# Later and smaller kernel banks, powers moved to GpSimd, and an output pair begun ahead of the gate product

### Which function is being tuned?

```python
proj = jnp.dot(h, p["w_in"])                              # h: RMSNorm + adaLN of x
pool_out = _pool_mixer(proj[..., :D_POOL], p["pool_w"], p["pool_scale"], rows)
ssm_out, finals = _ssm_mixer(proj[..., D_POOL:], p, h0)   # scan, gelu, y * sigmoid(y @ w_glu)
mix = jnp.dot(jnp.concatenate([pool_out, ssm_out], axis=-1), p["w_out"])
x = x + g1 * mix.astype(x.dtype)
h = _rmsnorm(x, p["norm_mlp"]) * (1 + sc2) + sh2
f = jnp.square(jax.nn.relu(jnp.dot(h, p["w_mlp1"])))
x = x + g2 * jnp.dot(f, p["w_mlp2"]).astype(x.dtype)
```

### What was edited?

- The last three squarings of the scan powers go from VectorE, ahead of the pooling windows, to GpSimd.
- The kernel banks come after groups 22, 25, 28 and behind the last group, not after groups 2, 5 and 22 (two). The tile of banks 0 and 1 is spread as one, banks 2 and 3 each by itself; bank 3's tile takes the place of the first, and waits until that is spread. The skip term is one product for four groups, and the product of the middle columns is made once, not for each direction.
- The ada units 14 to 19 are loaded ahead of the spreads; the stream's order is changed to match. Only units 20 and 21 are loaded behind them.
- The gate's weights are split into high and low before the states are added, the low part by GpSimd after its scan, into buffers of their own. The Gelu table is loaded before the states are taken.
- The pooled half of the first output pair stands ahead of the gate product; three keep-clock products are dropped there, and the others read another tile.

```diff
-ADA_STATES = {8: 6, 28: 7}
+ADA_STATES = {8: 6}
+KERNELS_AT = (N_SHARED - 1, N_SHARED + 2, N_SHARED + 5)
...
-    def spread_kernels(eng, half, positions):
-
+    def spread_kernels(eng, part):
+
+        tile, first, n, made = ((K01, 0, 16, 8), (KK[2], 16, 8, 12), (KK[3], 24, 8, 16))[part]
         eng.wait_ge(s.pl, WINDOWS)
         eng.wait_ge(s.pl_ctx, 1)
-        eng.wait_ge(s.kk, 8 * (half + 1))
+        eng.wait_ge(s.kk, made)
...
+        for n in range(FIRST_ADA3 + 2, FIRST_ADA3 + 6):
+            load_unit(n)
+        sp.wait_ge(s.pl, WINDOWS)
         sp.dma_start(PWS[:].rearrange("p i d -> p (i d)"), pool_w[:]).then_inc(s.pw_in, 16)
-        for n in (18, 19):
-            load_unit(n)
-        spread_kernels(sp, 0, range(L))
-        for n in (16, 17):
-            sp.wait_ge(s.loc, 16 * L)
-            load_unit(n)
-        spread_kernels(sp, 1, range(L))
+        for part in range(3):
+            spread_kernels(sp, part)
...
@@ GpSimd
+        for i in range(3, 6):
+            a, b = AR[i][:], AI[i][:, 1]
+            gp.wait_ge(s.a_pow, 1)
+            then(GP.tensor_tensor(AR[i + 1][:], a, a, ALU.mult))
...
+        gp.wait_ge(s.loc0, 16 * L)
         gp.wait_ge(s.loc, 16 * 2 * L)
         GP.memset(HF[:, 0:G * 2 * 19].rearrange("p (g r) -> p g r", r=19)[:, :, 2], 0.0).then_inc(s.hf_pad, 1)
+        split_lo(W_GLU)
@@ ScalarE
         def kernels_out(b):
             act.wait_ge(s.kk_mm, b + 1)
+            if b == 3:
+                act.wait_ge(s.loc0, 16 * L)
...
-        ada_out(8)
-        ada_out(9)
+        kernels_out(3)
+        for h in range(7, 10):
+            ada_out(h)
         act.wait_ge(s.pm_mm, 1)
...
+        split_hi(W_GLU)
+        preload(ACT.Gelu_apprx_tanh)
         act.wait_ge(s.hf_pad, 1)
         act.wait_ge(s.scan_g, 1)
         act.wait_ge(s.scan, 1)
         own_states(0, lambda out, src: S.activation(out, src, ACT.Copy).then_inc(s.hf, 1))
-        split_hi(W_GLU)
-        split_hi(W_GLU + 1)
-        preload(ACT.Gelu_apprx_tanh)
+        split_hi(W_OUT)
+        split_hi(W_OUT + 1)
         act.wait_ge(s.y2_mm, 1)
@@ VectorE
-        for i in range(3, 6):
-            squared_power(i, i == 5)
@@ TensorE
             if n == CTX_AT:
                 ctx_projection()
-                kernel_bank(0)
             if n == CTX_AT + 3:
-                kernel_bank(1)
                 ctx_means()
-            if n == N_SHARED - 1:
-                kernel_bank(2)
-                kernel_bank(3)
+            if n in KERNELS_AT:
+                kernel_bank(KERNELS_AT.index(n))
...
+        kernel_bank(3)
         states_taken(pe, G)
         ada_turn(6)
-        ada_turn(7)
-        for h in range(8, 10):
+        for h in range(7, 10):
             ada_half(h)
             ada_turn(h)
...
         last.then_inc(s.yt_mm, 1)
-        keep_clock(3)
...
+        pe.wait_ge(s.mix_lo, 4)
+        out_products(PAIR_OUT, 0, KB // 2)
         pe.wait_ge(s.y_lo, 1)
         for n in range(PAIR_GLU, PAIR_OUT):
```

More of the change, by code:

```diff
@@ L126, in build @@
     HLL = [at(f"w_lo{i}", [P, UNIT], R_A + (16 * i + 8) * KBYTE, F32R) for i in range(HL_RING)]
+    GLH, GLL = (at(f"w_glu_{n}", [P, UNIT], R_C + 13824 + 8 * KBYTE * i, F32R) for i, n in enumerate(("hi", "lo")))
     WIH = at("w_in_hi", [P, KB, HALF], R_B, F32R)
@@ L131, in build @@
     UF = UFT[:, 0:G * UCOLS].rearrange("p (g u) -> p g u", u=UCOLS)
-    B_BWD = at("b_bwd", [P, 2, G, SP], R_B + 22272)
+    BFW = [at(f"b_{n}", [P, 2, G, SP], R_B + 22272 + 4096 * i) for i, n in enumerate(("fwd", "bwd"))]
     PL = at("pooled", [P, 4, OWN], R_B + 22272 + 8192)
@@ L137, in build @@
     WT = at("to_state", [P, G, 2, P], R_C)
-    KK = [at(f"kernels{i}", [SP, G // 2, 15, SP], o) for i, o in enumerate((R_E, R_C + 10 * KBYTE))]
+    K01 = at("kernels01", [SP, G // 2, 15, SP], R_C + 9 * KBYTE)
+    KK = [K01[:, 0:8], K01[:, 8:16]] + [at(f"kernels{b}", [SP, G // 4, 15, SP], R_C + 9 * KBYTE + 7680 * (b % 3))[:] for b in (2, 3)]
     TB = at("to_state_t", [P, G, 2, L, SP], R_D)
@@ L164, in build @@
     WS = [at(f"win_cols{i}", [P, NEAR, NR], R_F + 1536 * (i + 1)) for i in range(2)]
-    WR = [at(f"win_rows{i}", [P, L, 2 * NR], o) for i, o in enumerate((R_B + 22272 + 6144, R_F + 4608))]
+    WR = [at("win_rows1", [P, L, 2 * NR], R_F + 4608)]
     IC = at("inv_count_sb", [P, WINDOWS, L, NR], R_F + 6656)
@@ L193, in build @@
     RSB = at("rstd_near", [P, 3, L, NR], base[0] - 2048)
+    PWS = at("pool_w_sb", [P, 4, P], base[0] - 2048)
     PFR = small("pow_from", [P, 2, G, L])
@@ L203, in build @@
     B1 = small("b_bar", [P, 2, G, SP])
-    BFW = [B1, B_BWD]
-    DS, DD = small("d_skip", [SP, G]), small("d_diag", [SP, G, SP])
+    DS, DD = small("d_skip", [SP, G]), at("d_diag", [SP, G, 2, SP], R_A)
     SQ = small("square", [P, KB, P])
@@ L213, in build @@
     SUM = [at(f"gemm_sum{i}", [P, 2, OWN], o_sq + 2304 + 1152 * i) for i in range(2)]
-    PWS = at("pool_w_sb", [P, 4, P], R_B + 22272 + 4096)
+    WR.insert(0, at("win_rows0", [P, L, 2 * NR], o_sq))
     ZC = at("z_near_ctx", [P, KB, CTX_NEAR], o_sq + 6720)
@@ L228, in build @@
              "pj_mm", "p2", "pp_mm", "pp", "ctx_mm", "ctx_pp", "ctx_pool_mm", "pl", "pl_ctx",  "ut_mm", "uf", "uf_wrap", "pc_in", "uc_mm", "u_ctx", "s_mm", "s_ev", "s_evb",
-             "a_pow", "fold_g", "scan", "scan_g", "fin", "fin_g", "fin_out", "hf", "hf_b", "hf_pad", "bfw", "dd", "kk_mm", "kk", "loc", "loc_mm", "preloaded", "y2_mm", "y2", "yt_mm", "yt",
+             "a_pow", "high_pow", "fold_g", "scan", "scan_g", "fin", "fin_g", "fin_out", "hf", "hf_b", "hf_pad", "bfw", "dd", "kk_mm", "kk", "loc0", "loc", "loc_mm", "preloaded", "y2_mm", "y2", "yt_mm", "yt",
              "y_hi", "y_lo", "pm_mm", "mix_hi", "mix_lo", "g_mm", "g_lot", "g_sum", "sig", "glu", "x1", "x1_sq", "n2_mm", "root2", "rinv2",
@@ L247, in ada_index @@
     def ada_index(n):
-        if FIRST_ADA3 + 2 <= n < FIRST_ADA3 + 6:
-            return n if n < FIRST_ADA3 + 4 else n - 4
         return n if n < FIRST_POOL else n - 2 if n < FIRST_GLU else n - 10
     def ada_unit_of(u):
-        if FIRST_ADA3 <= u < FIRST_ADA3 + 4:
-            return u + 4 if u < FIRST_ADA3 + 2 else u
         return u if u < FIRST_POOL else u + 2 if u < 20 else u + 10
@@ L269, in split_bufs, with lo_made @@
             return tuple(b[:, 4 * (w % 2):4 * (w % 2) + 4, :].rearrange("p k f -> p (k f)") for b in (WIH, WIL))
-        i = (w - W_GLU + 1) % HL_RING
+        if w == W_GLU:
+            return GLH[:], GLL[:]
+        i = (w - W_GLU) % HL_RING
         return HLH[i][:], HLL[i][:]
+    def lo_made(eng, w):
+        if w == W_GLU:
+            eng.wait_ge(s.w_lo_g, w + 1)
+        else:
+            eng.wait_ge(s.w_lo_v, w if w > W_GLU else w + 1)
     PAIR_GLU, PAIR_OUT, PAIR_UP, PAIR_DOWN, PAIRS = 0, 2, 6, 22, 26
@@ L349, in chunk_rows @@
             eng.dma_start(PC[:, :, j, :], P2C[j:P:L, :].rearrange("q (g c) -> q g c", g=G)).then_inc(s.pc_in, 16)
-    def spread_kernels(eng, half, positions):
+    def spread_kernels(eng, part):
+        tile, first, n, made = ((K01, 0, 16, 8), (KK[2], 16, 8, 12), (KK[3], 24, 8, 16))[part]
         eng.wait_ge(s.pl, WINDOWS)
         eng.wait_ge(s.pl_ctx, 1)
-        eng.wait_ge(s.kk, 8 * (half + 1))
-        kv = KK[half][:].rearrange("p g e c -> p g (e c)")
-        for j in positions:
-            eng.dma_start(LOC[j * SP:(j + 1) * SP, 16 * half:16 * half + 16, :], kv[:, :, (L - 1 - j) * SP:(L - 1 - j) * SP + P]).then_inc(s.loc, 16)
+        eng.wait_ge(s.kk, made)
+        kv = tile[:].rearrange("p g e c -> p g (e c)")
+        for j in range(L):
+            eng.dma_start(LOC[j * SP:(j + 1) * SP, first:first + n, :], kv[:, :, (L - 1 - j) * SP:(L - 1 - j) * SP + P]).then_inc(s.loc if part else s.loc0, 16)
     def first_super(eng, gs, tmps, post, settled):
@@ L514, in load_unit @@
                 else:
-                    sp.wait_ge(s.w_lo_v, weight_of(m) + 1)
+                    lo_made(sp, weight_of(m))
             sp.dma_start(RAW[n % RING][:], stream[n]).then_inc(unit_in[n % RING], 16)
@@ L604, in split_lo @@
             hi, lo = split_bufs(w)
-            c = slice(LO_DVE, UNIT)
+            c = slice(LO_DVE if w < W_GLU else 0, UNIT)
             GP.tensor_tensor(lo[:, c], raw_of(w)[:, c], hi[:, c].bitcast(F32), ALU.subtract).then_inc(s.w_lo_g, 1)
@@ L621, in _ @@
         scaled(2)
[L622 to L625, removed]
         gp.wait_ge(s.pow_ready, 1)
@@ L635, in _ @@
                 from_im(q + t - 7 if t > 6 else q)
+        for q in range(6, 8):
+            from_im(q)
+        for i in range(3, 6):
+            a, b = AR[i][:], AI[i][:, 1]
+            gp.wait_ge(s.a_pow, 1)
+            then(GP.tensor_tensor(AR[i + 1][:], a, a, ALU.mult))
+            then(GP.tensor_tensor(AI[i + 1][:, 0], b, b, ALU.mult))
+            then(GP.tensor_tensor(AR[i + 1][:], AR[i + 1][:], AI[i + 1][:, 0], ALU.subtract))
+            then(GP.tensor_tensor(AI[i + 1][:, 1], a, b, ALU.mult))
```

(88 more changed lines are left out.)

### What did one profiled run look like?

The page is one execution under the profiler, slowest core; times in us unless marked ns, Lnnn a source line. Parts: engine busy times, 40 slices in busy tenths (PEclk is TensorE's granted clock), DMA queues, the critical chain, the costliest instruction groups (busy, mean ns, idle before and its releaser), DMA issues. The chain is left out here.

```text
span 424.3 us, 8459 instructions; the slowest of 8 cores (410.5 to 424.3 us)
## 1 busy us (share of the span) xinstructions
PE 337.4 (80%) x3442; PEld 298.0 (70%) x3442; DVE 314.9 (74%) x595; ACT 186.3 (44%) x315; POOL 135.7 (32%) x169
## 2 busy tenths in 40 slices
PE   1244968988979988937709899769999998999992
PEld 1133734876767867926607589659999998999992
DVE  4849864999996995793299858853988986757724
ACT  4024334544413425605701779324667665455421
POOL 0009457999703600999984000000000000000000
PEclk9996979999998998966865999868999999999997
DMA  7999487454200200765489555796777778678201
GB/s 181 307 326 344 149 245 251 131 174 167 77 2 9 66 2 4 217 82 201 61 224 316 202 193 175 273 286 226 276 244 276 281 248 290 209 260 293 99 2 56
DMA packets 21318, 78.75 MB, mean 186 GB/s; under 512 B 6688, under 2 KB 10912, under 8 KB 12960
## 3 DMA queue, kind: packets, MB, share of 16 engines
q1 hardware_dynamic: 20528, 78.07, 57.7%
q10 hardware_dynamic: 752, 0.15, 0.2%
HBM read 75.23 MB, written 0.62 MB: 179 GB/s over the span
## 5 line engine op out<-in xcount | busy, mean ns | idle before, releaser
L1093 DVE TENSOR_TENSOR w_lo<-raw,w_hi 128x2048 fp32r<-128x2048 f32 x37 | 84.7, 2291 | 27.8 <-ACT w_hi L727 27.8
L727 ACT ACTIVATE w_hi<-raw 128x2048 fp32r<-128x2048 f32 x37 | 70.6, 1910 | 20.6 <-PE psum L1603 20.5
L1336 PE MATMUL psum<-raw,cond 128*32 128x128 f32 x768 | 32.7, 334 | 43.0 <-DMA raw<-stream 27.5
L1602 PE MATMUL psum<-h_mlp,w_hi 128*128 128x288 f32 x256 | 66.4, 354 | 0.0
L1602 PE MATMUL psum<-hidden,w_hi 128*128 128x288 f32 x256 | 63.5, 342 | 1.4 <-DVE hidden L1283 1.4
L1603 PE MATMUL psum<-h_mlp,w_lo 128*128 128x144 f32 x256 | 60.2, 235 | 0.0
L1336 PEld LDWEIGHTS psum<-raw,cond 128*32 128x32 f32 x768 | 26.3, 134 | 47.4 <-issue 26.8
L1603 PE MATMUL psum<-hidden,w_lo 128*128 128x144 f32 x256 | 58.8, 230 | 0.0
L1603 PEld LDWEIGHTS psum<-h_mlp,w_lo 128*128 128x128 f32 x256 | 51.2, 200 | 0.0
L1602 PEld LDWEIGHTS psum<-h_mlp,w_hi 128*128 128x128 f32 x256 | 50.3, 197 | 0.4 <-issue 0.4
L1602 PEld LDWEIGHTS psum<-hidden,w_hi 128*128 128x128 f32 x256 | 48.3, 188 | 1.6 <-DVE hidden L1283 1.6
(11 more groups left out here) (291 smaller groups left out, 713.8 us busy)
## 6 DMA issues: line engine op xcount, KB each, us to landing
raw<-stream SPq DMA_DIRECT2D x63, 1024.0 KB, 6.3
x<-x_tiles SPq DMA_DIRECT2D x9, 512.0 KB, 11.1
raw_in<-w_in_ssm SPq DMA_DIRECT2D x2, 1024.0 KB, 22.2
local<-kernels SPq DMA_DIRECT2D x16, 128.0 KB, 6.1
x_own_sb<-x_own SPq DMA_DIRECT2D x1, 576.0 KB, 6.2
y_out<-h_mlp_full SPq DMA_DIRECT2D x2, 288.0 KB, 2.1
b_raw<-b_in SPq DMA_DIRECT2D x1, 512.0 KB, 25.9
c_signed<-c_in SPq DMA_DIRECT2D x1, 512.0 KB, 16.7
```

Source lines behind the costliest of these rows:

```text
L727: S.activation(split_bufs(w)[0], raw_of(w)[:], ACT.Copy).then_inc(s.w_hi, 1)
L1093: tt(lo[:, c], raw_of(w)[:, c], hi[:, c].bitcast(F32), ALU.subtract).then_inc(s.w_lo_v, 1)
L1336: last = mm(ada_rows(h)[32 * t:32 * t + 32, :], CV[:, 4 * kh + k, :], RAW[n % RING][:, k * 512 + t * P:k * 512 + (t + 1) * P], start=(kh = ...
L1602: mm(o[:, 0:HL], hi[:, c], rows[:, k, :], start=(first and k == k0), stop=(last and k == k1 - 1), skip_group_check=True)
```

### How fast was the old version?

| | |
|---|---|
| time, median of 3 runs | 426.14 us (425.02 to 429.47) |
| the profiled execution's own time | 426.13 us |
| span of the slowest core (core 2) | 424.3 us |
| spans of all cores | 410.5 to 424.3 us |
| TensorE busy | 337.4 us (80%) |
| VectorE busy | 314.9 us (74%) |
| ScalarE busy | 186.3 us (44%) |
| GpSimd busy | 135.7 us (32%) |

### What was predicted before the run?

Chains across engines were taken to bound 137 to 242 us, meeting where TensorE adds the states, with the spread as new limit. States 12 us sooner, Gelu table 1.5, output half 1 to 2: 426 less 15 is 411 us, range 403 to 419.

### What happened to the run time?

Run time went down by 2.3%.

| | before | after |
|---|---|---|
| time, median of 4 runs | 426.3 us (425.02 to 429.47) | 415.89 us (415.41 to 416.47) |
| profiled execution | 426.13 us | 415.99 us |
| span of its slowest core | 424.3 us (core 2) | 414.2 us (core 7) |
| mean of the spans of its 8 cores | 418.2 us | 409.1 us |

The ratio is 0.9766 (95% interval 0.974 to 0.9793), 10.4 us less. The time is that of the slowest of eight cores, whose spans lie from 400.1 to 414.2 us in the same execution. What a part of the program is worth is therefore better seen in means over the cores. Executions in which half of the cores ran some per cent longer at a lower granted clock stand in none of the figures.

The account below looks back on a forecast made before the run.

Parts of the forecast that it names:

- The windows 5 us sooner: Front of the stretch: 8 us of power products leave VectorE, so the pooling windows start some 5 us earlier.
- The spread as the new limit: Kernel-tile spreading starts near 180, issue ends near 202 instead of 213.3, then some 23 us until the states are added.
- 12 us sooner: Where TensorE adds the carried states into y: near 224 us instead of about 236.9.
- the forecast's reason: Two kernel banks leave the first groups; group products no longer meet the slow spread, in which TensorE stood still 7.3 us.
- The scans as having room: GpSimd's fold ends near 217 and VectorE's second scan half near 216, ahead of adding the states near 224.
- The end of the stretch: Behind the states' addition: Gelu table already loaded, 1.5 us; first output half replaces idle products, 1 to 2 us.

### Why was the prediction right in the time, and where its steps were wrong?

The prediction gave 411 us with a range of 403 to 419. Measured were 415.9 us, ratio 0.9766 (0.974 to 0.9793). The figures below that are not times of a kernel are means over the eight cores, where nothing else is said.

**The main cause is at the front of the stretch: the pooling windows start 5.4 us sooner, and TensorE keeps its full clock over the first groups.** Before, VectorE made three squarings ahead of the windows, 8 us long, while GpSimd made its last two tables. The change moved both away from there. With both put back and all else as changed, the kernel took 424.9 us, ratio 0.9994 (0.9961 to 1.0028) to the kernel before. Almost all of the gain was gone, in the mean of the cores 8.5 us of 9.1. The other way round, with only the old order of the banks and spreads put back, 6.4 of the 9.1 us stayed.

**The windows 5 us sooner: right in size, wrong in its reason, and so partly luck.** The prediction named the squarings moved off VectorE. With only these put back the kernel took 415.5 us, and the mean of the cores rose by 0.7 us, because each of the eighteen steps then took 0.19 us, 4 us in all, which nearly fit into the 3.5 us that VectorE waits there for TensorE's first window product. In the kernel before, five of them took 0.93 to 1.15 us beside GpSimd's operations. So moving the tables into GpSimd's idle time is alone worth nearly all of it. The tables' move was part of the change and was overlooked. Whether the squarings' move alone would do as well was not tried. Of the 5.4 us only 3.9 reach the fourth group, as two window steps now take 1.09 and 1.03 us, not 0.36 and 0.29, beside GpSimd's two operations for the diagonal of the skip term.
The Trainium skill, "SBUF — State Buffer", section "SBUF: two separate sides", says that VectorE operations in a 2-port mode and GpSimd operations exclude each other on a shared pair of ports for a whole instruction, and so do VectorE operations with two SBUF inputs against GpSimd operations that read SBUF. By that rule short VectorE operations beside long GpSimd ones take about the length of the latter; the trace agrees, with 0.93 to 1.15 us against 0.19.

**The clock: missing from the prediction.** The fourth group needs VectorE's copies, which come behind the windows. In the kernel before, with a kernel bank ahead of it, TensorE waited 1.6 to 2.6 us there, and the twelve products behind the wait took 3.2 to 3.4 us on seven of eight cores. In the changed kernel it waits 0.6 to 2.4 us and they take 1.82 on all eight, at a granted clock of 1.00 from 152 to 170 us. With the banks moved back and the windows late, TensorE waited 5.1 us (3.7 on one core), the products took 3.44 us on six cores, and the granted clock of core 7 was 0.50 from 161 to 167 us, the level of 1.2 GHz. In that kernel the first spread came nearly 9 us later than in the changed kernel: 4.7 are the later fourth group and 4.2 the slower run after it. From the fourth group to the spread it is 25.8 us on each core at a clock of 1.00, 27.6 to 27.7 at 0.91, and 30.2 to 31.0 at 0.72 or 0.73. With the windows late, the rest of the change was worth 0.6 us in the mean of the cores.
The Trainium skill, "TensorE: Matmul & The Clock Gate", section "Part 1: The HAM clock gate", says that an idle TensorE falls back to 1.2 GHz and gets 2.4 GHz again by staying active. The trace agrees, with 3.44 against 1.82 us behind the wait.

**The spread as the new limit: right.** Foreseen were a start near 180, an end of issue near 202 and 23 us from there to the product with the states (which makes 225, not the 224 it wrote). Measured: 181.5, 204.3 and 22.0. With the last two adaLN units loaded between the first and second part of the spread, the local products start 8 us sooner, the product with the states 3.3 us sooner, and the time is 413.1 us. That the scans come earlier was right too: foreseen was GpSimd's fold from about 160 and VectorE's second half from about 190, measured were 159.7 and 188.7.

**The term that was mis-sized is "12 us sooner".** It set a typical core after the change against the slowest core before. The product with the states started at 236.9 us on core 2, but at 232.6 in the mean; after the change it starts at 226.3 in the mean and at 228.6 on the slowest core. The gain there is 6.3 us in the mean and 8.3 from slowest to slowest. This is the larger part of the 5 us by which the forecast was too low.

**The new bank order: its worth is not shown.** With the old order alone the kernel took 419.3 us, 2.7 us more in the mean, which looks like the forecast's reason come true. But the spread then ended sooner, and the scans came last. VectorE's copy of its states fell beside GpSimd's split of the gate's weights, took 4.5 us and not 0.9, and the product with the states ended at 232.3 us (230.0 as changed). Without that meeting, with the product waiting for ScalarE's copy alone, it would have ended near 227.9, an estimate from the same traces. So the 2.7 us can be the meeting alone. What the traces do show is a trade: VectorE's second half starts sooner with the new order (188.7 against 195.1), and the last spread is issued later (203.7 against 198.1).

**The scans as having room: true but for the same meeting.** With some 6 us of work added to each the kernel took 420.4 us and the mean rose by 6.0. VectorE's copy fell beside GpSimd's 4.51 us split and took 5.05 us. An estimate from the traces, with the product waiting for ScalarE's copy alone, leaves 1.5 us for the added work and 4.5 for this meeting.

**The end of the stretch, 2.5 to 3.5 us from the Gelu table and the pooled half: made, and partly given back.** With the end of the stretch as before and the rest as changed, the time from the states to the norm is 3.2 us longer, but the next stretch, up to the MLP's first tile, is 1.4 us shorter, as it waits for weights that come no sooner. The kernel took 415.9 us, 0.4 us more in the mean of all runs, 1.9 in the profiled ones.

### What carries over to other kernels?

Small VectorE operations that show 1 us where they should show 0.2 have a neighbour: look at what GpSimd runs in those microseconds and move that before moving the small ones. Then look at what the moved work meets in its new place. Before taking work out of a place where TensorE waits, ask whether that work was also holding its clock; shorten the wait first. When a part is undone to find its worth, check in the trace that the loss is that part's and not a new meeting of two engines. On eight cores compare means over the cores, or slowest with slowest, never one core's stage times with an estimate for a typical one, and try suspected parts together as well as one at a time: here one of two moves undone cost 0.7 us and both undone 8.5.

### What did the runs show of the hardware that had not been expected?

- The same 128x32 VectorE operation took 0.19 us alone and 0.93 to 1.15 us beside GpSimd's 128x512 table steps and 64x1024 copy and fill; a 64x1024 pair of copies 0.83 us alone and 5.05 us beside one GpSimd operation of 4.51 us.
- In the first spread TensorE stopped inside a bank with nothing to wait for, 7.33 us in the kernel before (3.4 to 7.4 over the cores) and 3.82 on the slowest core with the banks put back early. With the banks after the later groups the longest such stop on core 7 was 0.47 us. The profile calls it issue; what supplies the instructions was not measured.
- Spreads of 64 KB took more than half the time of those of 128 KB. Eight transfers of 128 KB were issued in 9.2 us (the second spread before) and 9.1 (the first after), eight of 64 KB in 6.9 and 6.5, in the mean of the cores. So the two halves took 13.6 us of the queue where the whole had taken 9.2, though one transfer alone landed sooner (median 2.9 against 5.1 us from issue).
